# Dense feed-forward products computed turned, and the last down products taken unit by unit

### What is the reference?

```python
def swiglu(h, w_gate, w_up, w_down):
    return (jax.nn.silu(h @ w_gate) * (h @ w_up)) @ w_down
...
        h = rmsnorm(x, norm_ffn_g[layer])
        if layer % 2 == 0:
            ffn = swiglu(h, ffn_w_gate[layer // 2], ffn_w_up[layer // 2], ffn_w_down[layer // 2])
        else:
            ffn = moe_ffn(h, moe_router[layer // 2], moe_w_gate[layer // 2],
                          moe_w_up[layer // 2], moe_w_down[layer // 2])
        x = x + ffn
    return rmsnorm(x, final_norm_g)
```

### What was edited?

The gate and up products of the dense part are computed turned: a 128 x 128 block of weights is the stationary operand and the 256 tokens move, so that hidden channels lie on the output's partitions and `act` comes out ready for the down products; the transposes of `act` in the dense part go. A token's norm factor is then no scalar of a partition but runs along the row. TensorE makes a row of the factors by two small products between the first and the second gate unit of chunk 0, ScalarE copies it to SBUF one weight conversion later, and VectorE multiplies gate and silu(gate) by it. ScalarE takes the silu in SBUF. The expert part keeps its form, but the last expert's last down products take the first unit into both banks before the second unit.

```diff
...
-                if name == "mix_norm":
+                if name in ("mix_norm", "ffn_norm"):
                     pe.wait_ge(dve_step, base[key][2] + 3)
                     for t in range(NT):
                         last = pe.matmul(MB[3][:, t * P:(t + 1) * P],
-                                         r_all[:, 2 * layer, t:t + 1].broadcast_to([P, P]), ident, start=True, stop=True)
+                                         r_all[:, 2 * layer + (name == "ffn_norm"), t:t + 1].broadcast_to([P, P]),
+                                         ident, start=True, stop=True)
                 elif name == "pool_out":
...
+            def wide_turned(u, turns, bank0, n=None, between=None):
+                for half in range(2):
+                    lo_ready(u + half, turns)
+                    hi, lo = (col_view(w[slot_of(u + half)], FCH) for w in (w_hi, w_lo))
+                    for k in range(4):
+                        kk = 4 * half + k
+                        if n is not None:
+                            if kk == 2:
+                                turn_last(0)
+                            h_ready(n, kk)
+                        h = (hT_hi[:, kk, :], hT_lo[:, kk, :])
+                        for m in range(FB):
+                            part = tuple(x[:, k, m * P:(m + 1) * P] for x in (hi, lo))
+                            last = product(PB[bank0 + m // 2][:, (m % 2) * SEQ:(m % 2 + 1) * SEQ], part, h,
+                                           kk == 0 and m % 2 == 0, kk == KC - 1 and m % 2 == 1)
+                    last.then_inc(unit_used, 1)
+                    if half == 0 and between:
+                        between()
+            def dense_chunk(u0, o, c, opens):
+                pe.wait_ge(gate_scaled, c)
+                wide_turned(u0 + 4, o, 0)
+                pe.wait_ge(act_made, c)
+                wide_turned(u0 + 6, o, 2)
+                pe.sem_inc(act_turned, 1)
+                down(u0 + 8, o, c - 1, NT, False, opens)
...
-                    if i == 0 and not final:
+                    if i == 0 and not final and tiles < NT:
                         turn_act(c + 1, tiles)
...
             def dense():
-                wide(FFN0, 0, 0, (hT_hi, hT_lo), NT, 1)
-                wide(FFN0 + 2, 0, 2, (hT_hi, hT_lo), NT)
-                ffn_loop(FFN0, 0, 0, (hT_hi, hT_lo), NT)
+                def norm_row():
+                    h_ready(1, KC - 1)
+                    stage("ffn_norm", 0, 0)
+
+                wide_turned(FFN0, 0, 0, 1, norm_row)
+                wide_turned(FFN0 + 2, 0, 2)
+                pe.sem_inc(act_turned, 1)
+                dense_chunk(FFN0, 0, 1, True)
+                with pe.Fori(2, NF) as j:
+                    dense_chunk(FFN0, j - 1, j, False)
                 last_down(FFN0 + 40)
...
-                for cc in range(2):
-                    cs = slice(cc * 512, (cc + 1) * 512)
-                    for i in range(2):
-                        if cc == 0:
-                            pe.wait_ge(aT_lo_made, c * 2 + (i + 1))
-                            lo_ready(u + i, turns)
-                        hi, lo = (row_view(w[slot_of(u + i)]) for w in (w_hi, w_lo))
+                for i in range(2):
+                    pe.wait_ge(aT_lo_made, c * 2 + (i + 1))
+                    lo_ready(u + i, turns)
+                    hi, lo = (row_view(w[slot_of(u + i)]) for w in (w_hi, w_lo))
+                    for cc in range(2):
+                        cs = slice(cc * 512, (cc + 1) * 512)
                         for k in range(2):
                             last = product(MB[cc][:, :], (aT_hi[:, 2 * i + k, 0:P], aT_lo[:, 2 * i + k, 0:P]),
                                            (hi[:, k, cs], lo[:, k, cs]), False, i == 1 and k == 1)
-                    last.then_inc(y_done, 1)
+                        if i == 1:
+                            last.then_inc(y_done, 1)
...
+            def take_silu_turned(c):
+                act_e.wait_ge(gate_scaled, c + 1)
+                flat = silu_g[:, :, :].rearrange("p t n -> p (t n)")
+                act_e.activation(flat, flat, ACT.Silu).then_inc(silu_made, 1)
+            def split_act(u, turns, c, half):
+                act_e.wait_ge(act_made, c + 1)
+                if half is not None:
+                    act_e.wait_ge(unit_used, turns * RAW + (u + 9 + half))
+                bs = slice(0, FB) if half is None else slice(2 * half, 2 * half + 2)
+                act_e.activation(aT_hi[:, bs, :], blocks(act)[:, bs, :], ACT.Copy).then_inc(aT_hi_made, 2 if half is None else 1)
...
                 convert(u0 + 5 + AHEAD, o)
+                if tiles == NT:
+                    convert(u0 + 6 + AHEAD, o)
+                    take_silu_turned(c)
+                    convert(u0 + 7 + AHEAD, o)
+                    convert(u0 + 8 + AHEAD, o)
+                    split_act(u0, o, c, 0)
+                    convert(u0 + 9 + AHEAD, o)
+                    split_act(u0, o, c, 1)
+                    return
...
                 if tiles == NT:
                     ahead(u0, turns)
-                ahead(u0 + 1, turns)
-                take_silu(u0 + 1, turns, c0, tiles)
-                ahead(u0 + 2, turns)
-                ahead(u0 + 3, turns)
-                if tiles == NT:
-                    take_turned(c0, None, tiles)
+                    ahead(u0 + 1, turns)
+                    take_r_row(0, "ffn_norm")
+                    ahead(u0 + 2, turns)
+                    take_silu_turned(c0)
+                    ahead(u0 + 3, turns)
+                    split_act(u0, turns, c0, None)
+                else:
+                    ahead(u0 + 1, turns)
+                    take_silu(u0 + 1, turns, c0, tiles)
+                    ahead(u0 + 2, turns)
+                    ahead(u0 + 3, turns)
...
+            def scale_gate(u, turns, c):
+                dve.wait_ge(unit_used, turns * RAW + (u + 1))
+                if not (isinstance(c, int) and c == 0):
+                    dve.wait_ge(act_made, c)
+                r2 = r_row.unsqueeze(1).broadcast_to([P, 2, SEQ])
+                for b in range(2):
+                    last = v.tensor_tensor(blocks(silu_g)[:, 2 * b:2 * b + 2, :],
+                                           PB[b][:, :].rearrange("p (c n) -> p c n", c=2), r2, ALU.mult)
+                last.then_inc(gate_scaled, 1)
+            def scale_silu(c):
+                dve.wait_ge(silu_made, c + 1)
+                r4 = r_row.unsqueeze(1).broadcast_to([P, FB, SEQ])
+                v.tensor_tensor(blocks(silu_g), blocks(silu_g), r4, ALU.mult).then_inc(silu_scaled, 1)
+            def take_act_turned(u, turns, c):
+                dve.wait_ge(unit_used, turns * RAW + (u + 1))
+                dve.wait_ge(silu_scaled, c + 1)
+                if not (isinstance(c, int) and c == 0):
+                    dve.wait_ge(aT_hi_made, c * 2)
+                    dve.wait_ge(aT_lo_made, c * 2)
+                for b in range(2):
+                    last = v.tensor_tensor(blocks(act)[:, 2 * b:2 * b + 2, :],
+                                           PB[2 + b][:, :].rearrange("p (c n) -> p c n", c=2),
+                                           blocks(silu_g)[:, 2 * b:2 * b + 2, :], ALU.mult)
+                last.then_inc(act_made, 1)
+            def rest_act(c, half):
+                dve.wait_ge(aT_hi_made, c * 2 + (2 if half is None else half + 1))
+                bs = slice(0, FB) if half is None else slice(2 * half, 2 * half + 2)
+                rest(aT_lo[:, bs, :], blocks(act)[:, bs, :], aT_hi[:, bs, :]).then_inc(aT_lo_made, 2 if half is None else 1)
...
+            def dense_points(u0, o, c):
+                for i in range(4, 7):
+                    convert(u0 + i + AHEAD, o)
+                    if i == 5:
+                        scale_gate(u0 + 5, o, c)
+                scale_silu(c)
+                convert(u0 + 7 + AHEAD, o)
+                take_act_turned(u0 + 7, o, c)
+                convert(u0 + 8 + AHEAD, o)
+                rest_act(c, 0)
+                convert(u0 + 9 + AHEAD, o)
+                rest_act(c, 1)
...
-                for i in range(4):
-                    if i == 3:
-                        take_act(u0 + 3, turns, c0, tiles)
-                    if i or tiles == NT:
+                if tiles == NT:
+                    ahead(u0, turns)
+                    ahead(u0 + 1, turns)
+                    dve.wait_ge(act_step, base[("ffn_norm", 0, 0)][1] + 6)
+                    scale_gate(u0 + 1, turns, c0)
+                    ahead(u0 + 2, turns)
+                    scale_silu(c0)
+                    ahead(u0 + 3, turns)
+                    take_act_turned(u0 + 3, turns, c0)
+                    rest_act(c0, None)
+                    dense_points(u0, turns, c0 + 1)
+                else:
...
```

More of the change, by code:

```diff
@@ L104 @@
     "bounds": (0, 1, 9),
-    "mix_norm": (1, 6, 3), "ffn_norm": (0, 5, 3), "last_norm": (0, 5, 5),
+    "mix_norm": (1, 6, 3), "ffn_norm": (1, 6, 3), "last_norm": (0, 5, 5),
```

(23 more changed lines are left out.)

### What does the profiler show before the change?

How to read it: one execution, slowest core, us unless ns; L and a number is a source line. 1 busy time by engine, 2 the same in 40 slices (tenths; PEclk the granted TensorE clock), 3 DMA queues, 4 the chain that set the end, 5 groups by cost and what they waited for, 6 DMA issues and landing times.

```text
span 1738.0 us, 24731 instructions
## 1 busy us (share of the span) xinstructions
PE 1723.4 (99%) x8464; PEld 1411.0 (81%) x8464; DVE 1356.0 (78%) x1259; ACT 1100.1 (63%) x957; POOL 95.7 (6%) x84
## 2 busy tenths in 40 slices
PE   9999999999999999999999999999999999999997
PEld 8987878888899878788878878888888888788786
DVE  6779865444467698688888888888888888888897
ACT  5664364434345653577777777777777777777775
POOL 2001110000000011210000000000000000000000
PEclk9999999999999999999999999999999999999999
DMA  9545446555536454589999999999999999999994
GB/s 329 187 147 169 168 147 203 183 180 187 185 118 198 137 168 152 176 309 368 367 366 376 362 373 372 360 372 371 349 386 358 364 380 355 363 388 351 385 395 158
DMA packets 211489, 489.26 MB, mean 282 GB/s; under 512 B 8798, under 2 KB 13022, under 8 KB 211312
## 3 DMA queue, kind: packets, MB, share of 16 engines
q1 hardware_dynamic: 206864, 474.10, 76.5%
q0 software_dynamic: 4576, 14.49, 2.3%
HBM read 482.52 MB, written 7.86 MB: 282 GB/s over the span
## 4 chain that ended last, share of the span: by engine, by line
PE 98%; ACT 1%; DVE 1%; issue 0%; DVEq 0%; ACTq 0%
PE PB L630 23%; PE PB L632 23%; PE PB L631 23%; PE MB L630 7%; PE MB L632 7%; PE MB L631 7%; PE PB L1006 2%; PE MB L818 1%; PE MB L793 0%; PE PB L654 0%; PE MB L1071 0%; ACT w_hi L1175 0%; PE MB L725 0%; PE MB L726 0%; DVE w_lo L1538 0%; ACT hT_hi L1188 0%
## 5 line engine op out<-in xcount | busy, mean ns | idle before, releaser
L1538 DVE TENSOR_TENSOR w_lo<-raw,w_hi 128x2048 fp32r<-128x2048 f32 x452 | 1021.6, 2276 | 237.0 <-ACT w_hi L1175 214.1
L1175 ACT ACTIVATE w_hi<-raw 128x2048 fp32r<-128x2048 f32 x452 | 858.8, 1901 | 219.9 <-PE PB L632 203.8
L630 PE MATMUL PB<-w_hi,e_hi 128*128 128x512 f32 x896 | 356.2, 397 | 0.0
L631 PE MATMUL PB<-w_lo,e_hi 128*128 128x512 f32 x896 | 353.9, 395 | 0.0
L632 PE MATMUL PB<-w_hi,e_lo 128*128 128x512 f32 x896 | 353.9, 395 | 0.0
L630 PE MATMUL PB<-w_hi,hT_hi 128*128 128x512 f32 (+2 forms) x608 | 233.2, 384 | 0.0
L632 PE MATMUL PB<-w_hi,hT_lo 128*128 128x512 f32 (+2 forms) x608 | 229.7, 378 | 0.0
L631 PE MATMUL PB<-w_lo,hT_hi 128*128 128x512 f32 (+2 forms) x608 | 229.3, 377 | 0.0
L630 PE MATMUL MB<-w_hi,aT_hi 128*128 128x512 f32 x560 | 226.5, 404 | 0.6 <-DVE aT_lo L1542 0.6
L632 PE MATMUL MB<-w_hi,aT_lo 128*128 128x512 f32 x560 | 220.9, 395 | 0.0
L631 PE MATMUL MB<-w_lo,aT_hi 128*128 128x512 f32 x560 | 220.8, 394 | 0.0
(11 more groups left out here) (324 smaller groups left out, 1500.2 us busy)
## 6 DMA issues: line engine op xcount, KB each, us to landing
raw<-in_moe_w_gate SPq DMA_DIRECT2D x112, 1024.0 KB, 7.4
raw<-in_moe_w_up SPq DMA_DIRECT2D x112, 1024.0 KB, 7.4
raw<-in_moe_w_down SPq DMA_DIRECT2D x112, 1024.0 KB, 7.3
raw<-in_w_in SPq DMA_DIRECT2D x50, 1024.0 KB, 5.1
raw<-in_ffn_w_gate SPq DMA_DIRECT2D x14, 1024.0 KB, 5.0
raw<-in_ffn_w_up SPq DMA_DIRECT2D x14, 1024.0 KB, 5.0
raw<-in_ffn_w_down SPq DMA_DIRECT2D x14, 1024.0 KB, 4.9
raw<-in_w_branch SPq DMA_DIRECT2D x8, 1024.0 KB, 5.0
```

The lines of the kernel that those rows point to most:

```text
L630: pe.matmul(out, lhs[0], rhs[0], start=first, stop=False)
L631: pe.matmul(out, lhs[0], rhs[1], start=False, stop=False)
L1175: act_e.activation(w_hi[slot_of(u)][:, 0:n], raw[u % RAW][:, 0:n], ACT.Copy).then_inc(hi_made, 1)
L1538: v.tensor_tensor(w_lo[slot_of(u)][:, 0:n], raw[u % RAW][:, 0:n], w_hi[slot_of(u)][:, 0:n].bitcast(F32), ALU.subtract).then_inc(lo_made, 1)
```

### How fast was the old version?

| | us |
|---|---|
| median of three runs | 1740.13 (1739.73 to 1740.14) |
| the profiled execution's own time | 1739.79 |
| its span in the profile | 1738.0 |
| TensorE busy (share of the span) | 1723.4 (99%) |
| VectorE busy | 1356.0 (78%) |
| ScalarE busy | 1100.1 (63%) |
| TensorE's idle time before the last expert's last down products, ended by VectorE's `aT_lo` | 0.62 |

### What was expected?

TensorE was taken to bound the kernel where the change acts, so only its own queue and forced waits count. The terms -6.2 + 1.0 + 1.45 - 0.7 = -4.4 us gave 1735.7 us, range 1733.6 to 1738.0.

### Faster or slower?

Change in run time: -0.13%.

The changed kernel takes 1737.85 us (median of 20 executions, 1736.38 to 1739.48) against 1739.97 us (20 executions, 1738.84 to 1741.48) before: a ratio of 0.9987, 95% interval 0.9981 to 0.9993, 2.1 us less. The profiled execution took 1737.95 us, with a span of 1736.1 us against 1738.0.

The account below looks back on a forecast made before the run.

Parts of the forecast that it names:

- the case that was given 0.25: Whole kernel: a time within 0.2% of the kernel before, neither faster nor slower by more; chance 0.25.
- The transposes: Dense stage, TensorE's queue: eight transposes removed in each of seven chunks, 0.88 us a group, 6.2 us gained.
- The wait for the norm's factors: Start of the dense stage: 1.05 us waiting plus 0.4 us for two row products and restart, 1.45 us lost.
- The pace of the turned products: Dense gate and up products: 1,344 of 256 columns replace 672 of 512, about 1 us lost over 672 pairs.
- VectorE's added work: Dense stage: about 2 us more VectorE work a chunk, at least 2.8 us slack per new step, no other wait.
- The end: Last down products: first unit's second-bank products fill TensorE's 0.6 us wait; the chain moves up 0.6 to 0.8 us.
- The strongest rival: Dense loop: turned products 6 ns slower than mixer's, 8 us lost, near 1743.8 us; slower by over 0.2% given 0.05.

Follow-up runs that it names:

- run 6: Not a run: part of "run 6 ns slower in the dense loop", the pace claimed by the strongest rival.

### Why was the prediction right in its direction and too large in its size?

The prediction was 1735.7 us, 4.4 us faster, with a range of 1733.6 to 1738.0 and 0.70 on faster by over 0.2%. Measured were 1737.85 us against 1739.97, 2.1 us: faster and within the range, but by 0.13%, which is the case that was given 0.25, and half of the forecast. The gain comes from the eight transposes that left each dense chunk, on an engine that didn't wait there: the dense stage took 240.13 us in place of 242.43. Almost two thirds of it were given back in the same stage (3.9 of 6.2 us), and in the median about one more microsecond was lost outside the part that was changed. That the result is still within the range is owed to the range's width: the term for the pace was too small, and a fall of the clock and a second wait weren't in the sum.

**The transposes: right.** The forecast took 0.88 us a chunk, 6.2 us in all, off TensorE's own queue. The dense stage became 2.3 us shorter, and with the next two terms that is the 6.2 us: 6.2 - 1.65 - 2.25 = 2.3. With the old order at the end put back into the changed kernel, the stage took 240.14 us.

**The wait for the norm's factors: right.** TensorE needs a row of the norm's factors before the second gate unit; forecast 1.45 us. TensorE stood from its product at 257.55 us until the factors came and went on with the next at 259.24, which with the two small products and the longer first step behind them cost 1.65 us.

**The pace of the turned products: the mis-sized step.** The forecast took the 0.1174 us that a 256-column product takes in one mixer stretch, and so put the loss against the wide products at about 1 us. The dense stage has two paces. From 259.24 us to the end of chunk 1, 336 products ran at 117.3 ns, but chunks 2 to 6, 960 products, at 118.7 ns, so against 0.2333 us for a 512-column product the loss is about 2.25 us. Writing out TensorE's loop over dense chunks left the 118.7 ns as they were (stage 240.13 us), so the loop doesn't cause it. With one float32 product ahead of each chunk's gate products, chunks 1, 3 and 5 ran at 117.3 ns and 2, 4 and 6 at 118.7. What picks the value stays open. The second pace was there to be read in the trace before: one projection in layer 1 has it.

```profile
543.87 0.28 PE L631 MATMUL PB<-hT_lo,w_hi 128*128 128x256 f32 x1
...
560.72 0.28 PE L632 MATMUL PB<-hT_hi,w_lo 128*128 128x256 f32 x1
```

This is the timeline of TensorE of the kernel before; 142 steps in 16.85 us are 118.7 ns each. Nor does the stretch that was priced keep its pace: where only the last down products were reordered, so that all up to this mixer was as in the kernel before, the same 142 steps took 17.04 us, 120.0 ns each.

```profile
59.45 0.28 PE L631 MATMUL PB<-hT_lo,w_hi 128*128 128x256 f32 x1
...
76.49 0.28 PE L632 MATMUL PB<-hT_hi,w_lo 128*128 128x256 f32 x1
```

So in the mixers the pace belongs to the execution and not to the code alone, while the dense stage showed 117.3 and 118.7 ns at the same places behind the wait for the factors in the four traces without the extra products. Priced from both stretches of the trace before, the term would have been given as 0.9 to 2.8 us (672 pairs of 0.2346 or 0.2374 us against 0.2333). The Trainium skill's page "TensorE: Matmul & The Clock Gate", section "Wait — 56ns, not 53.3ns?", gives a start-to-start time of N / 2.4 GHz plus about 2.5 ns at the full clock; by it 256 columns would be an estimated 109.2 ns and 512 columns 215.8. The trace doesn't agree: 117.3 or 118.7 and 233.3 ns for these products of the 4-byte type float32r, and the measurement decides.

**VectorE's added work: right in the dense stage, and one wait missed.** The forecast was that it costs nothing and that no wait but the one for the factors would come. VectorE is busy 137.8 us of the 242 around the dense stage, 16.6 more than before, and TensorE's only new wait there is the one for the factors. But early in the last expert TensorE waits 0.36 us for VectorE's rest of a weight unit, in each traced kernel with turned dense products and in none without. Just ahead of it VectorE takes up the last expert's `act` after 1.17 us without work in place of 0.80; why is open.

**The end: right.** The forecast was 0.7 us from taking the first unit into both banks before the second. The first unit's products for the second bank cover the 0.62 us wait, and from the last gate and up product to the last down product the kernel before with only this part of the change took 11.83 us in place of 12.71, 0.88 us less.

**The clock: not in the forecast.** The terms as measured, with the wait in the last expert, give -6.2 + 1.65 + 2.25 - 0.9 + 0.4 = -2.8 us. The changed kernel's 9 executions with a mean granted clock of 0.998 or more have a median of 1736.62 us, 3.1 below the 1739.76 of 39 executions of the kernel before with such a clock. The other 11 have 0.997 and a median of 1738.59. In the traced one of these the granted clock fell to half after 1.8 us of 16-column router products in layer 1, and 12 wide products behind them took 4.42 us in place of 2.88, 1.5 us more. With these router products put between the wide ones, in the changed kernel, no execution of 11 showed 0.997, and the median was 1736.67 us, 0.9980 of before (0.9971 to 0.9989). The same move in the kernel before gave 0.9999 (0.9990 to 1.0008). Both kernels without the fall are 3.0 us apart (1736.67 and 1739.70). So that fall, and not the dense stage, lifts the changed kernel's median by about 1.2 us, and that of the kernel before by no more than 0.2 (1739.90 to 1739.70).

The mean clock says that the fall isn't made by the change alone: of 54 executions of the kernel before, 15 showed 0.997, though no trace here shows one of these. Whether the change makes it more frequent stays open. Variants that have the turned products and the router products in one piece showed it in 11 of 20 executions (the change itself), 1 of 11 (the old order at the end) and 5 of 11 (the loop written out). The Trainium skill's page "TensorE: Matmul & The Clock Gate", section "Part 1: The HAM clock gate", says that the chip watches TensorE's activity in windows that run freely and don't start with the kernel, which would let the same program meet the fall in one execution and not in the next. The executions agree in that the same kernel comes in both kinds, 11 and 9 of 20; no run here shows the windows themselves. By the section "Wait — 56ns, not 53.3ns?" of that page of the Trainium skill, products of 512 columns at the lower level start 426.7 ns apart, and the trace agrees with 0.427 us.

**The strongest rival** in the prediction was that the turned products, twice as many as before, run 6 ns slower in the dense loop than in the mixers, which would have made the kernel slower. It didn't come: they ran 1.3 ns slower than the mixer stretch that was priced, and with the loop written out as well.

### What carries over to other kernels?

Where one engine is never idle, a change that takes work out of its queue is worth that work less every new wait and every nanosecond of pace over all the products that change shape: price the pace from several stretches of the trace, since 1.4 ns on 960 products came to 1.3 us, nearly as much as the 1.65 us that the wait at the start cost. When a gain of a few microseconds comes out half as large, sort the executions by their granted clock before looking for a cause in the code that was changed; a piece of narrow products ahead of wide ones, far from the change, can hold part of the answer. Such narrow products can cost less when they are dealt out among wide ones: here that took the changed kernel's median from 1737.85 to 1736.67 us.

### What did the runs show of the hardware that was not expected?

Identical 256-column products, in the same order, step at one of a few paces, constant over a stretch: in the dense stage 117.3 or 118.7 ns, and in one mixer stretch 117.4 ns in the kernel before and 120.0 in one that differs from it only far behind that stretch. The granted clock fell to half for 3.4 us within a stretch in which TensorE had no idle time of more than 0.4 us; its products had 16 columns for 1.8 us shortly before. With the same narrow products dealt out among the wide ones the clock stayed at 1.00, at no cost: both together took 4.65 us, as against 4.67 in the kernel before in one piece at the full clock and 6.20 in the changed kernel with the fall.
